# Order of the attention units in the even layer: a context unit after every two latent units of its head

**Trace summary.** The page is one execution under the profiler, slowest core; times in us unless marked ns, Lnnn a source line. Parts: engine busy times, 40 slices in busy tenths (PEclk is TensorE's granted clock), DMA queues, the critical chain, the costliest instruction groups (busy, mean ns, idle before and its releaser), DMA issues.

```text
span 1950.8 us, 25497 instructions
## 1 busy us (share of the span) xinstructions
PE 1806.7 (93%) x10110; PEld 1530.5 (78%) x10110; DVE 1150.5 (59%) x1773; ACT 662.5 (34%) x1088; POOL 186.5 (10%) x207
## 2 busy tenths in 40 slices
PE   5898979989999999999999998878887999999998
PEld 1897869867888888887777888668776778888776
DVE  3677657754756766554443757769675654444544
ACT  3222236634431222213243432144244432232342
POOL 2367210000200000000000200010000010000000
PEclk8898989999999999999999999799999999999999
DMA  7433300001044434531111121100002222223231
GB/s 307 142 125 120 117 3 1 1 24 64 22 151 152 148 136 159 194 119 65 65 65 65 48 107 65 44 22 1 1 1 87 77 75 87 106 86 108 87 108 65
DMA packets 31002, 166.89 MB, mean 86 GB/s; under 512 B 4144, under 2 KB 4656, under 8 KB 16688
## 3 DMA queue, kind: packets, MB, share of 16 engines
q1 hardware_dynamic: 29024, 163.60, 23.6%
q10 hardware_dynamic: 1872, 1.82, 0.3%
HBM read 163.31 MB, written 2.10 MB: 85 GB/s over the span
## 4 chain that ended last, share of the span: by engine, by line
PE 74%; DVE 10%; issue 5%; DVEq 4%; ACT 4%; DMA 1%; POOL 1%; ACTq 0%; SPq 0%; POOLq 0%
PE PS L297 12%; PE PS L301 11%; PE PS L299 11%; PE PS L563 8%; PE PS L565 7%; PE PS L564 7%; PE PS L1017 3%; PE PS L330 2%; PE PS L331 2%; PE PS L332 2%; DVEq L1067 2%; PE PS L1005 1%; DVE w_lo L286 1%; DVE cat_od L1722 1%; DMA mod_raw<-modw 1%
## 5 line engine op out<-in xcount | busy, mean ns | idle before, releaser
L297 PE MATMUL PS<-HT,w_hi 128*128 128x512 f32 (+1 forms) x1232 | 377.7, 355 | 10.1 <-DVE HT L471 4.9
L301 PE MATMUL PS<-HT,w_lo 128*128 128x512 f32 (+1 forms) x1232 | 370.8, 349 | 0.0
L299 PE MATMUL PS<-HT,w_hi 128*128 128x512 f32 (+1 forms) x1232 | 370.4, 349 | 0.0
L286 DVE TENSOR_TENSOR w_lo<-w_raw,w_hi 128x2048 fp32r<-128x2048 f32 x103 | 236.2, 2294 | 159.5 <-ACT w_hi L280 151.7
L563 PE MATMUL PS<-w_hi,a_ring 128*128 128x512 f32 x680 | 275.3, 405 | 18.8 <-DVE a_ring L630 10.2
L564 PE MATMUL PS<-w_lo,a_ring 128*128 128x512 f32 x680 | 267.1, 393 | 0.0
L297 PEld LDWEIGHTS PS<-HT,w_hi 128*128 128x128 f32 x1232 | 206.8, 189 | 52.6 <-issue 6.7
L280 ACT ACTIVATE w_hi<-w_raw 128x2048 fp32r<-128x2048 f32 x103 | 196.3, 1905 | 141.9 <-PEq L595 69.3
L301 PEld LDWEIGHTS PS<-HT,w_lo 128*128 128x128 f32 x1232 | 206.9, 189 | 30.9
L299 PEld LDWEIGHTS PS<-HT,w_hi 128*128 128x128 f32 x1232 | 206.8, 189 | 30.8
L921 DVE SCALAR_TENSOR_TENSOR yb<-PS,cws,yb 128x511 f32<-128x511 f32 (+1 forms) x132 | 83.2, 658 | 169.5 <-ACTq L887 165.6
(11 more groups left out here) (278 smaller groups left out, 2739.3 us busy)
## 6 DMA issues: line engine op xcount, KB each, us to landing
w_raw<-wpack SPq DMA_DIRECT2D x103, 1024.0 KB, 4.8
m_raw<-modu SPq DMA_DIRECT2D x80, 512.0 KB, 4.2
mod_raw<-modw SPq DMA_DIRECT2D x8, 1024.0 KB, 19.5
X<-x SPq DMA_DIRECT2D x1, 2048.0 KB, 8.8
out<-X SPq DMA_DIRECT2D x4, 512.0 KB, 2.6
X<-ctx SPq DMA_DIRECT2D x1, 1024.0 KB, 11.1
alnb<-aln ACTq DMA_DIRECT2D x1, 512.0 KB, 3.8
csn<-rope_ev ACTq DMA_DIRECT2D x1, 256.0 KB, 4.9
```

Of the source, the lines that this page charges most:

```text
L286: nc.vector.tensor_tensor(w_lo[r][:, :], w_raw[r][:, :], w_hi[r][:, :].bitcast(F32), ALU.subtract).then_inc(wl_ready, 1)
L297: nc.tensor.matmul(o, wh, xh, start=start, stop=False)
L299: nc.tensor.matmul(o, wh, xl, start=False, stop=False)
L301: last = nc.tensor.matmul(o, wl, xh, start=False, stop=stop)
```

**Timings so far.**

| What | Value |
|---|---|
| Time, median of 3 runs | 1956.66 us (1950.23 to 1956.75) |
| The profiled execution's own time | 1952.59 us |
| Its span in the profile | 1950.8 us |
| Busy TensorE (matmul), share of the span | 1806.7 us, 93% |
| Busy VectorE | 1150.5 us, 59% |
| Busy ScalarE | 662.5 us, 34% |
| Mean granted TensorE clock | 0.972 |

**Computes.**

```python
def block_attention(q, k, v, scale):
    def one_block(q_blk):                       # 128 queries
        s = jnp.einsum('bqgrd,bkgd->bgrqk', q_blk, k, preferred_element_type=jnp.float32) * scale
        p = jax.nn.softmax(s, axis=-1).astype(v.dtype)
        return jnp.einsum('bgrqk,bkgd->bqgrd', p, v)
    ...

def even_mixer(...):
    ...
    att = block_attention(q, concat([k_ctx, k]), concat([v_ctx, v]), scale)   # latent: 4 blocks x 8 heads
    o_lat = jnp.concatenate([a_lat, att], axis=-1) @ w_out
    ...
    att_ctx = block_attention(q_ctx, k_ctx, v_ctx, scale)                     # context: 2 blocks x 8 heads
    o_ctx = jnp.concatenate([a_ctx, att_ctx], axis=-1) @ w_out
```

**Modification.** It alters the list of units for the even layer alone. Each head now gives two latent units, one context unit, two latent units, one context unit; before, all latent units of all heads came ahead of all context units. The number of units, what each computes, and the steps of each engine for a unit stay the same.

```diff
         def units(odd, half=None):
             if odd:
                 return [(h, t, NT, 0) for h in range(4 * half, 4 * half + 4) for t in range(LT)]
-            return [(h, t, NT, 0) for h in range(HEADS) for t in range(LT)] + \
-                [(h, t, 2, LT) for h in range(HEADS) for t in range(LT, NT)]
+            return [unit for h in range(HEADS) for i in range(2)
+                    for unit in ((h, 2 * i, NT, 0), (h, 2 * i + 1, NT, 0), (h, LT + i, 2, LT))]
```

**Forecast.** The prediction took a longer loop through ScalarE's copy as the new bound: 9.4 us for three units instead of 8.15, fifteen full groups adding 19 us, some 1.5 given back, plus 17 us: 1973 us, range 1964 to 1981.

**Effect.** The kernel now needs 0.97% more time.

The kernel became slower: 1972.49 us (median of 4 runs, 1969.8 to 1975.09) against 1953.45 us for the kernel before (4 runs, 1949.02 to 1956.75). The ratio is 1.0097, 95% interval 1.0074 to 1.0121, so about 19 us more, between 14 and 24.

The account below looks back on a forecast made before the run.

Parts of the forecast that it names:

- the ends of the list: First and last groups, with the vanished hand-over between kinds of unit: claimed to give back some 1.5 us of 19.
- The loop and its size: From ScalarE's copy to the next pair's first exponentials 6.3 us, plus 3.1 for the following latent unit: 9.4 a group.
- Which work is on the loop: Behind the first latent unit's copy: its values, the second's transposes, the next first unit's scores, maxima, exponentials; 5.7 us with copy.
- TensorE's wait: TensorE in the new order: claimed to wait about 1.9 us in each group, mostly ahead of the first unit's values.
- the 6.3 us part: Copy through next pair's first exponentials, with hand-overs: spanned two latent units before, now a context and a latent unit.
- The gaps were not there to be filled: Context units' idle TensorE time: VectorE and ScalarE's loop costs the same in any order, at least 8.05 us against 8.15.
- Small terms off: Old order's latent unit, TensorE bound: transposes 0.66, scores and query transpose 1.15, values 1.34, together 3.15 us.

**Why the prediction was right.**

A unit is one head with one block of 128 queries; a latent unit has six key tiles, a context unit two. The kernel became 19 us slower because, with a context unit behind every two latent units (a pair), each such group of three units runs on a loop through three engines. The loop goes from ScalarE's copy of the first unit's transposed probabilities over TensorE's products of that unit with the values and its transposes of the second unit to the scores, maxima and exponentials of the next pair's first unit. After a further turn of VectorE and ScalarE come the exponentials of that pair's second unit, and only behind these does ScalarE make the next copy. That loop takes 9.45 us (9.48 as a mean over the middle groups), where two latent units and a context unit took 2 x 3.21 + 1.85 = 8.27 us in the old order. Sixteen groups times 1.2 us are 19 us; the ends of the list take some off, and the attention stage grew by 17.9 us in the trace. The prediction was a group of 9.4 us, against 8.15 us before, and plus 17 us.

**The loop and its size: right.** The prediction added it up from rows of the kernel before: copy 0.81, values 1.34, transposes 0.66, scores 1.05, maxima 0.96, exponentials 0.90, with the hand-overs between engines 6.3 us, and 3.1 us for the following latent unit. The trace after has 6.37 and 3.08 us; in it the values of the first unit of one pair start at 309.95 us and those of the next at 319.40. The edge that closes the loop is an order within ScalarE: the exponentials of unit u+1 stand ahead of the copy of unit u. The trace shows that copy behind exponentials that came late, while its input was there. With the copy put first in each pair's first unit the group fell to 8.92 us and the time to 1965.3 us (1972.5 before that edit), with no work removed. The Trainium skill, page "PSUM — Partial Sum Buffer", section "Engine vs sequencer instructions", says that the queues of ScalarE, VectorE and GpSimdE are strictly first in, first out. The trace agrees: the copy's transposes had ended at 317.39 us, and it began at 318.55, when the exponentials ahead of it were done.

**Which work is on the loop: right.** Half of the products with the values left out in the first unit of each pair made attention 10.0 us shorter; the same work left out in the second unit, 0.7 us. These are rows of the same line and the same duration, and those of the one unit count in full while those of the other hardly count at all. A busy share or a sum per line could not have told them apart.

**TensorE's wait: in the right place.** The prediction had TensorE wait about 1.9 us a group, mostly ahead of the first unit's values. In the new order's rows from 290 to 414 us it waited 0.85 us there and 0.4 us ahead of the context unit's scores in each group, and it was idle for 17.3 of 124 us, 1.3 us a group. The 1.9 us is what a sum of TensorE's work leaves of 9.4 us; matmul rows overlap, so busy time reads longer than that sum.

**Why the old order did not suffer.** The same edges were there, but the 6.3 us part spanned two latent units, and those needed 6.3 us of TensorE anyway (2 x 3.16 in the chain of waits). With a context unit in the place of one of them the part kept its length (it holds the values, transposes, scores, maxima and exponentials of latent units only), while the work that it overlaps shrank. Then the turn of the next latent unit had to follow behind it.

**The gaps were not there to be filled: right.** A context unit takes 1.85 us with only about 1.2 us of TensorE work, which is what makes interleaving look good. The prediction held that these gaps belong to VectorE and ScalarE, which take turns on each unit, 1.85 us a context unit and 3.1 a latent one in any order, so that no order could gain more than about 0.1 us a group (8.05 us for 8.15). In the old order with half the values left out of every latent unit, 21 us less TensorE work, attention shortened by only 5.4 us and a latent unit stopped at 3.09 us, on those turns: its chain of waits went round VectorE and ScalarE alone, 3.08 us a turn. By these figures a group could not go under 2 x 3.09 + 1.85 = 8.03 us, 0.24 us under the old order's 8.27. The turns were measured in the old order; that they cost the same in every order is argued and not shown. The Trainium skill, page "Perfetto Trace Analysis", section "Optimization Strategy", says that interleaving regimes with different most-contended engines may improve performance. Here it did not: by TensorE's weight loads, busy 19.12 of 20 us among the old order's latent units (340 to 360 us) and 6.64 of 10 us among its context units (380 to 390 us), the two kinds of unit look like two such regimes, but by their waits both sit on or just above the same turns of VectorE and ScalarE.

**Small terms off, and some luck.** The prediction took a latent unit of the old order as 3.15 us, bound by TensorE. Its mean was 3.21 us: the 6.3 us loop was already just above TensorE's 6.3 us for two units, so that units took 3.16 and 3.22 us in turn, and a single unit of 3.57 us, not explained, adds the rest. In the old order's chain of waits (start, us, what) every second unit's values row is 0.06 us longer:

```profile
301.76 1.34 PE PS L1017 x12
...
304.93 1.40 PE PS L1017 x12
...
308.15 1.34 PE PS L1017 x12
```

For the middle one the copy ran from 303.87 to 304.67 us, and the first of its weights began to load at 304.72. So the old group took 8.27 us for the 8.15 forecast, and the new one 9.48 for 9.4; in the difference, 1.21 for 1.25 us, the two misses cancel in the main. Fifteen groups of 1.21 us are 18.2 us, of which the ends of the list gave back 0.3 us and not the 1.5 forecast. That the predicted 1973 us lies so close to the measured 1972.49 us is partly luck: the forecast difference was 2 us too small, and it was added to 1956.66 us for the kernel before, whose median with one run more is 1953.45 us.

What stays open: with the copy put first the group still takes 8.92 us and not 8.27. Its trace shows TensorE waiting in each group 0.4 us for the low part of the context unit's queries and 0.17 us for the normalised probabilities; no run took these waits away.

**What to carry to other kernels.**

When several engines walk one list of units in fixed step orders, write down the loops: which step of unit u+1 stands, on some engine, ahead of a step of unit u, and how many units such a loop spans. Its length divided by the units that it spans is a lower bound on the time per unit, and changing the order of unlike units changes what it spans though no instruction changes. Idle TensorE time in short units is not free capacity until it is shown that the other engines' turns leave room for it; leaving out some of TensorE's work, at one place at a time, shows that in one run.

**What the runs showed of the hardware.**

A TensorE that reads as fully busy need not be the bound alone. In the old order's latent units (285 to 365 us) it was busy 79.86 of 80 us; with half of the products with the values left out of each it still read 75.71 of 80 us, though 0.67 us of work per unit of 3.2 had gone and the pace changed by 0.12. Matmul rows overlap (in the new order, with half of the first unit's products left out, the remaining six rows last 0.94 us together where twelve last 1.60, both with a tail of about a quarter microsecond), so small waits hide between them. The weight-load rows showed the difference better: 76.03 of 80 us before, 62.55 with half of these products left out. The two stretches (us, busy us of PE, PEld, DVE, ACT and POOL, granted clock, DMA share, GB/s), first the old order, then the same with the products left out:

```profile
285.00:365.00 80.00, 79.86 (x626) 76.03 (x625) 59.25 (x151) 49.29 (x101) 0.00 (x0) 1.00 0.01 1
```

```profile
285.00:365.00 80.00, 75.71 (x494) 62.55 (x493) 57.09 (x156) 49.21 (x104) 0.00 (x0) 1.00 0.00 1
```
